# Cached keys and values read four tokens to a partition in a decode attention stage

## The edit

A page of 128 tokens is now read as 32 groups of four neighbouring tokens, one group of 8 KB to a partition, so that a page lies on 32 partitions, and four pages of a quad lie on the four quarters of one buffer. A column block of the buffer then holds one token of each group, of all four pages. The scores come out in that order of tokens, and the bias is computed, stored and read in the same order. A quad's keys are waited for together and loaded again together. The store of the bias becomes 64 transfers instead of 16, its first half one part earlier. The page table is loaded in its own order.

```diff
@@ -2627,21 +2627,24 @@
                         sp.dma_start(idx[:], io["page_table"].rearrange("b n -> (b n)").rearrange("(j p) -> p j", p=P),
                                      allow_slow_non_contiguous=True).then_inc(indexed, 16)
                     elif (j, i) == (0, 1):
-                        for e in range(2):
-                            half = g.pages[:].rearrange("o (b n e) -> o b n e", b=NSEQ, e=2)[:, :, :, e]
-                            sp.dma_start(half, io["page_table"][:, e * (NPG // 2):(e + 1) * (NPG // 2)].unsqueeze(0),
-                                         allow_slow_non_contiguous=True).then_inc(listed, 16)
+                        sp.dma_start(g.pages[:], io["page_table"].rearrange("b n -> (b n)").unsqueeze(0)).then_inc(listed, 16)
                         for name, dst in (("after", after), ("upto", upto), ("new_mask", bias_n)):
                             sp.dma_start(dst[:], io[name]).then_inc(const, 16)
-                    elif (j, i) == (EARLY - 1, 0):
-                        for x in range(2):
-                            sp.wait_ge(read, x + 1)
-                            for c in range(x * NSEQ, (x + 1) * NSEQ):
-                                sp.dma_start(bias_past[c].rearrange("h g t -> g h t"), out[:, c, :]).then_inc(stored, 16)
+                    elif (j, i) in ((EARLY - 2, 1), (EARLY - 1, 0)):
+                        store_bias(1 - i)
+
+                def store_bias(part):
+
+                    sp.wait_ge(read, part + 1)
+                    for c in range(part * NSEQ, (part + 1) * NSEQ):
+                        e, x = divmod(c, 2)
+                        for t in range(4):
+                            dst = bias_past[2 * e + t % 2, :, x, t // 2].rearrange("h n g -> n h g")
+                            sp.dma_start(dst, out[:, c, t * ROWS:(t + 1) * ROWS]).then_inc(stored, 16)
 
                 over_tiles(sp, load, special)
-                sp.wait_ge(stored, 32 * NSEQ)
-                sp.wait_ge(listed, 32)
+                sp.wait_ge(stored, 128 * NSEQ)
+                sp.wait_ge(listed, 16)
 
             @block.gpsimd
             def _(pool):
@@ -2704,7 +2707,8 @@
                         e, x = divmod(c, 2)
                         own = lft[e // 4][:, e % 4, x * HG:(x + 1) * HG, :].rearrange("p g h -> p (g h)")
                         behind = tot[1][:, e, x * HG + 1:(x + 1) * HG + 1, :].rearrange("p g h -> p (g h)")
-                        nc.tensor.matmul(work[:, c % NSEQ, :], own, after[:], start=True, stop=False)
+                        nc.tensor.matmul(work[:, c % NSEQ, :].rearrange("p (x g) -> p x g", x=4), own,
+                                         after[:].rearrange("p (g x) -> p x g", x=4), start=True, stop=False)
                         mm = nc.tensor.matmul(work[:, c % NSEQ, :], behind, g.ones[:], start=False, stop=True)
                     mm.then_inc(summed, 1)
 
@@ -2761,7 +2765,7 @@
                     dve.wait_ge(gated, j * 2 + (i + 2))
                     dve.wait_ge(branch, j * 2 + (i + 3))
                     if isinstance(j, int) and (j, i) == (EARLY - 1, 0):
-                        dve.wait_ge(stored, 32 * NSEQ)
+                        dve.wait_ge(stored, 128 * NSEQ)
                     nc.vector.tensor_tensor(blocks_of(out), blocks_of(gate[:]), acc[1][:, :, 0:TB], ALU.mult)\
                         .then_inc(mixed, 1)
                     dve.wait_ge(mixed, j * 2 + (i + 2))
@@ -2823,7 +2827,7 @@
         kt = [[g.mem_kt[:].rearrange("p a k -> p (a k)").rearrange("p (x c k) -> p x c k", x=2, c=PAIRS),
                g.mem_v[:].rearrange("p a k -> p (a k)").rearrange("p (x c k) -> p x c k", x=2, c=PAIRS)],
               [g.sb(ctx, f"d_kt{par}", [P, 2, PAIRS, P]) for par in range(2)]]
-        ring = [g.sb(ctx, f"d_ring{x}", [P, QUAD, 2, P]) for x in range(2)]
+        ring = [g.sb(ctx, f"d_ring{x}", [P, 2, QUAD, P]) for x in range(2)]
         p_new = g.sb(ctx, "d_p_new", [P, TS])
         pt = g.sb(ctx, "d_pt", [P, 2, P])
         nm, lp, cr = ([g.sb(ctx, f"d_{x}{e}", [P, PIECES]) for e in range(2)] for x in ("nm", "lp", "cr"))
@@ -2882,23 +2886,29 @@
                     return nc.values_load_multi_w_load_instructions(g.pages[0:1, ds(c * CH, CH)], engines=(mybir.EngineType.SP,),
                                                                     min_val=0, max_val=keys.shape[0] - 1)[1]
 
+                def load(dst, src, page, s, ok):
+
+                    half, i = divmod(s, QUAD)
+                    sp.dma_start(dst[i * ROWS:(i + 1) * ROWS, half * QUAD:(half + 1) * QUAD, :],
+                                 src[page].rearrange("(g x) h d -> g x (h d)", x=QUAD)).then_inc(ok[s], 16)
+
                 first = pages(0)
                 for s in range(CH):
-                    sp.dma_start(k_in[:, s, :], keys[first[s]].rearrange("t h d -> t (h d)")).then_inc(k_ok[s], 16)
+                    load(k_in, keys, first[s], s, k_ok)
                 with sp.Fori(0, CHUNKS - 1) as c:
                     ahead, now = pages(c + 1), pages(c)
                     for half in range(2):
+                        sp.wait_ge(k_turned, c * CH + (half + 1) * QUAD)
                         for s in range(half * QUAD, (half + 1) * QUAD):
-                            sp.wait_ge(k_turned, c * CH + (s + 1))
-                            sp.dma_start(k_in[:, s, :], keys[ahead[s]].rearrange("t h d -> t (h d)")).then_inc(k_ok[s], 16)
+                            load(k_in, keys, ahead[s], s, k_ok)
                         sp.wait_ge(valued, c * 8 + (4 * half + 4))
                         for s in range(half * QUAD, (half + 1) * QUAD):
-                            sp.dma_start(v_in[:, s, :], values[now[s]].rearrange("t h d -> t (h d)")).then_inc(v_ok[s], 16)
+                            load(v_in, values, now[s], s, v_ok)
                 final = pages(CHUNKS - 1)
                 for half in range(2):
                     sp.wait_ge(valued, 8 * (CHUNKS - 1) + 4 * half + 4)
                     for s in range(half * QUAD, (half + 1) * QUAD):
-                        sp.dma_start(v_in[:, s, :], values[final[s]].rearrange("t h d -> t (h d)")).then_inc(v_ok[s], 16)
+                        load(v_in, values, final[s], s, v_ok)
                 sp.wait_ge(k_turned, NSEQ * NPG)
                 sp.dma_start(w_last, io["w_fox_o"].rearrange("(k p) c -> p k c", p=P)).then_inc(last_ok, 16)
                 for s in range(2):
@@ -2912,9 +2922,9 @@
                         pool.wait_ge(pturned, step_of((half - 2) * QUAD + QUAD - 1) + 1)
                     for pp, par in SETS:
                         row = ROWS * (2 * pp + par)
-                        src = bias_past[2 * b + par, 4 * pp:4 * pp + 4, 2 * QUAD * x:2 * QUAD * (x + 1)]\
-                            .rearrange("i g t -> i (g t)").unsqueeze(1).broadcast_to([4, LSEQ, 2 * QUAD * PAGE])
-                        pool.dma_start(ring[x][row:row + ROWS].rearrange("r m k t -> r (m k t)"), src).then_inc(biased[x], 16)
+                        src = bias_past[2 * b + par, 4 * pp:4 * pp + 4, x]\
+                            .rearrange("i y n g -> i (y n g)").unsqueeze(1).broadcast_to([4, LSEQ, 2 * QUAD * PAGE])
+                        pool.dma_start(ring[x][row:row + ROWS].rearrange("r y m t -> r (y m t)"), src).then_inc(biased[x], 16)
 
                 def raw_half(j, x):
                     if j or x:
@@ -2961,7 +2971,9 @@
                 def turn(u, i):
                     n = u * QUAD + i
                     s = n % CH
-                    pe.wait_ge(k_ok[s], 16 * (n // CH + 1))
+                    if i == 0:
+                        for page in range(QUAD):
+                            pe.wait_ge(k_ok[s + page], 16 * (n // CH + 1))
                     if n >= 2:
                         pe.wait_ge(kt_ok, n - 1)
                     for c in range(PAIRS):
@@ -2978,7 +2990,7 @@
                     else:
                         half, m = divmod(b * (PIECES - 1) + v - 1, QUAD)
                         for x in range(2):
-                            mm = nc.tensor.transpose(ptp[:, k % 2, x, :], ring[half % 2][:, m, x, :], g.ident[:])
+                            mm = nc.tensor.transpose(ptp[:, k % 2, x, :], ring[half % 2][:, x, m, :], g.ident[:])
                     mm.then_inc(pturned, 1)
 
                 def scores(k):
@@ -3008,7 +3020,9 @@
                         for x, (pp, par) in enumerate(SETS):
                             if v:
                                 n = u * QUAD + 2 * y + par
-                                pe.wait_ge(v_ok[n % CH], 16 * (n // CH + 1))
+                                if (y, x) == (0, 0):
+                                    for page in range(QUAD):
+                                        pe.wait_ge(v_ok[n % CH + page], 16 * (n // CH + 1))
                             values = v_in[:, n % CH, pp * 2 * P:(pp + 1) * 2 * P] if v else g.v_s[0:TS, pp * 2 * P:(pp + 1) * 2 * P]
```

(12 more changed lines are left out.)

## The program it belongs to

```python
past_k = cache_fox_k[page_table].reshape(db, past_len, H_F, D_F)      # 8 x 4096 x 8 x 64, fp32
past_v = cache_fox_v[page_table].reshape(db, past_len, H_F, D_F)
past_lf = cache_fox_logf[page_table].reshape(db, past_len, H_F)
...
c_all = lax.cumsum(lf_all, axis=1)
fo = fox_attention(fq, c_all[:, offset:], offset, k_all, v_all, c_all)
...
s = jnp.einsum('bqhd,bkhd->bhqk', qi, k, preferred_element_type=F32) * scale
s = s + ci.astype(F32).transpose(0, 2, 1)[..., None] - ckT
p = jax.nn.softmax(s, axis=-1)
return jnp.einsum('bhqk,bkhd->bqhd', p.astype(v.dtype), v)
```

## Where the time went without the edit

| what | before |
|---|---|
| time, median of three | 3419.07 us |
| profiled execution, its own time | 3422.63 us |
| its span | 3420.8 us |
| TensorE matmuls busy | 3124.2 us (91%) |
| VectorE busy | 1241.9 us (36%) |
| ScalarE busy | 975.8 us (29%) |
| GpSimd busy | 930.0 us (27%) |
| DMA, mean over the span | 108 GB/s |

### Profiler output for the unedited kernel

The page is one execution under the profiler, slowest core; times in us unless marked ns, Lnnn a source line. Parts: engine busy times, 40 slices in busy tenths (PEclk is TensorE's granted clock), DMA queues, the critical chain, the costliest instruction groups (busy, mean ns, idle before and its releaser), DMA issues. The chain is left out here.

```text
span 3420.8 us, 60114 instructions
## 1 busy us (share of the span) xinstructions
PE 3124.2 (91%) x22058; PEld 2828.8 (83%) x22058; DVE 1241.9 (36%) x2305; ACT 975.8 (29%) x1945; POOL 930.0 (27%) x825
## 2 busy tenths in 40 slices
PE   7999998996987998688999899999795999998997
PEld 6999998996886998456888666666595999998997
DVE  6433333334207333464200123222355433333335
ACT  5333332001101112354000244434326333332002
POOL 0444442333220221022111112112072444442331
PEclk9999999998998999899999999999897999999998
DMA  6222224211111111301111499998533222214212
GB/s 223 76 75 75 75 82 148 95 56 37 31 45 51 50 38 60 124 26 43 46 50 37 127 301 296 299 305 285 189 111 102 76 75 75 75 63 171 96 58 79
DMA packets 312589, 369.96 MB, mean 108 GB/s; under 512 B 24608, under 2 KB 209388, under 8 KB 311156
## 3 DMA queue, kind: packets, MB, share of 16 engines
q1 hardware_dynamic: 301012, 352.12, 31.7%
q0 software_dynamic: 11424, 15.76, 1.7%
HBM read 321.58 MB, written 46.20 MB: 108 GB/s over the span
## 5 line engine op out<-in xcount | busy, mean ns | idle before, releaser
L798 PE MATMUL u_b<-xc_hi_f,u_w_hi 128*128 128x272 f32 x2464 | 718.5, 292 | 33.7 <-DVE br L897 13.5
L798 PE MATMUL u_b<-xc_hi_f,u_w_lo 128*128 128x272 f32 x2464 | 716.3, 291 | 0.0
L798 PE MATMUL u_b<-xc_lo_f,u_w_hi 128*128 128x272 f32 x2464 | 712.8, 289 | 0.0
L798 PEld LDWEIGHTS u_b<-xc_hi_f,u_w_hi 128*128 128x128 f32 x2464 | 467.2, 190 | 35.4 <-issue 35.3
L798 PEld LDWEIGHTS u_b<-xc_lo_f,u_w_hi 128*128 128x128 f32 x2464 | 468.2, 190 | 0.0
L798 PEld LDWEIGHTS u_b<-xc_hi_f,u_w_lo 128*128 128x128 f32 x2464 | 467.0, 190 | 0.0
L767 POOL TENSOR_TENSOR u_w_lo<-br,u_w_hi 128x512 fp32r<-128x512 f32 x231 | 299.2, 1320 | 335.5 <-ACT u_w_hi L819 335.5
L897 DVE TENSOR_TENSOR br<-br,u_b 128x272 f32<-128x272 f32 x440 | 184.5, 436 | 552.1 <-PE u_b L798 546.6
L831 ACT COPY br<-u_b 128x272 f32<-128x272 f32 x352 | 126.5, 386 | 424.6 <-PE u_b L798 423.4
L1079 DVE SCALAR_TENSOR_TENSOR br<-f_acc,br 128x1092 f32 x80 | 103.5, 1294 | 323.9 <-PE f_acc L211 323.9
L2968 PEld LDWEIGHTS d_ktp<-ident_sb,br 128*128 128x128 f32 x1024 | 117.3, 145 | 82.3 <-DMA br<-cache_fox_k 45.5
(11 more groups left out here) (441 smaller groups left out, 6335.7 us busy)
## 6 DMA issues: line engine op xcount, KB each, us to landing
br<-cache_fox_k SPq DMA_DIRECT2D x256, 256.0 KB, 5.6
br<-cache_fox_v SPq DMA_DIRECT2D x256, 256.0 KB, 6.5
hid_d<-br SPq DMA_DIRECT2D x44, 544.0 KB, 3.2
mem<-w_ffn_down SPq DMA_DIRECT2D x80, 256.0 KB, 2.9
mem<-w_out SPq DMA_DIRECT2D x24, 512.0 KB, 4.1
mem<-w_ffn_gate SPq DMA_DIRECT2D x11, 1024.0 KB, 5.6
br<-w_ffn_up SPq DMA_DIRECT2D x11, 1024.0 KB, 5.5
br<-w_ffn_gate SPq DMA_DIRECT2D x11, 1024.0 KB, 5.7
```

The source lines that it names most:

```text
L798: mm = nc.tensor.matmul(dst, wt[:, q, k, :], src[:, q, k, :], start=(k == 0 and x == 0 and q not in (3, 6)), stop=(k == H - 1 and x == 2), ...
```

## Measured

The kernel now needs 5.4% more time.

The kernel became slower: 3604.93 us (median; 3599.40 to 3610.91) against 3418.89 us, a ratio of 1.054 (95% interval 1.0525 to 1.0556), that is 186 us more. The profiled execution took 3599.40 us, its span is 3597.6 us.

The account below looks back on a forecast made before the run. The prediction took DMA and TensorE, close together, to bound the cached-attention stage. At about 240 GB/s, 134.5 MB would take 560 us instead of 450, +110 us on 3418.89 us; it forecast 3525 us, range 3388 to 3605.

Parts of the forecast that it names:

- What bounds the stage: Cached-attention stage: DMA 0.92 busy, TensorE 418 of 450 us; faster transfers return some 32 us, slower ones cost full length.
- The lower rate of the quarter: Page loads in the cached-attention stage: rate falls by a fifth, to about 240 GB/s, 560 us instead of 450, +110 us.
- The reason given for halting at a fifth: Page loads: half the rate would add 400 us and more, but landing times hold queueing and a quad's quarters are queued together.
- The hint itself: Bias loads on a quarter of the partitions: 6.4 us for 128 KB, where twice the bytes needed 5.6 to 6.5 us.
- The prediction's estimate by that figure: Cached-attention stage: 32 partitions reach 8 of 16 ports, near 218 GB/s; about 617 us, +167 us.
- the rival: Cached-attention stage: quarters overlap, 8 KB pieces beat 2 KB, key and value waits go; about 3390 us; chance of faster 0.27.
- the hope behind longer pieces: Page loads: 8 KB pieces move faster than 2 KB ones, part of the case for about 3390 us.
- Waiting for a whole quad: Key reloads in the cached-attention stage: now wait for a whole quad, pointing to slower as well; no size given.
- The bias store: Bias store: 16 to 64 issues at 0.6 us, some 38 us of SyncE time; half starts a tile earlier, should hide.

## Review

### Why the prediction was right on the side and short on the size

The main cause: a page that lands on 32 neighbouring partitions holds the DMA engines half again as long for each byte, in a stage that the DMA engines nearly filled already. While at work on the pages, that is per time of its packets, an engine moved 20.9 GB/s before the change and 13.9 GB/s after it; the stage moved 299 GB/s before and 224 GB/s after, with the engines busy all the time; 511 us of stage became 686 us. With only the landing put back to all 128 partitions the kernel took 3457 us instead of 3605 us: 148 of the 186 us.

The forecast was 3525 us, within 3388 to 3605 (the 110 us of its sum on top of 3419 would be 3529); measured were 3604.93 us. The direction and its reason were right. That the median still falls inside the range is luck: it lies 0.07 us below the upper end, and two of the four times lie above it.

- **What bounds the stage: right for the loss, incomplete for the gain.** The prediction read that DMA (0.92 busy) and TensorE (418 of 450 us busy) stood close together, so that a gain was capped at some 32 us and a loss came in full. The loss did come in full. It overlooked a third limit: SyncE, which issues the loads, waited for only 4.1 of 440 us before the change. With the same number of issues no kernel came out clear below the 3419 us of before, the one with each page on all partitions and the waits of before included (3420 us). With one transfer of 1 MB for four neighbouring pages, 8 KB pieces on all 128 partitions and a quarter of the issues, the kernel took 3399 us, 20 us less; SyncE then waited 210 of 440 us. How much of the 20 us comes from fewer issues was not taken apart.
- **The lower rate of the quarter: right in kind, too small.** The prediction took the bias loads, 128 KB on 32 partitions in the time that 256 KB needed elsewhere, as a hint of a lower rate, and guessed a loss of a fifth: 240 GB/s, 560 us for 134.5 MB, +110 us. Two terms of that sum were off, the rate above all. It was 222 GB/s over the stage, a quarter below the 297 of before. And 134.5 MB are the bytes of a stretch of 450 us, while the stage of 511 us moves some 152 MB. At the guessed 240 GB/s these take 633 us, +122; at the measured 222 GB/s they take the 685 us that the stage lasted, +174. So the rate, guessed too high, hid some 52 us, and the stage, taken too short, some 12. The reason given for halting at a fifth, that the four pages of a quad on different quarters overlap, did not keep the rate up: with four quarters queued one behind another an engine still lost a third of its speed. The hint itself was no proof: the bias loads come by another queue, and no run tells why they were slow.
- **Which partitions, not how many.** Spread over every fourth partition, 32 pieces of 8 KB a page, the kernel took 3481 us and an engine moved 21.4 GB/s, as before. On 64 neighbouring partitions, two tokens to each, it took 3633 us at 13.0 GB/s, in one run. The slow forms send the first two pages of a quad to the lower 64 partitions and the last two to the upper 64. By the order of issue, then, the transfers of one moment mostly write one half of the partitions; this is argued, and the trace doesn't show the ports themselves. The Trainium skill, SBUF — State Buffer, section Door 1, says that partitions 0 to 31 and 0 to 63 reach the same 8 of 16 ports, with an asymptote near 218 GB/s. The rates lie near it, 224 GB/s for the change and 211 GB/s on 64 partitions in the stretch from 1950 to 2400 us, the bias and weights in them, though the one run on 64 was 6% below the other. The prediction's estimate by that figure, +167 us for the stage, was nearer than the +110 us that was taken; it too counts the bytes of 450 us alone.
- **The length of the pieces: the rival falls.** With the page on the quarter but in pieces of 2 KB the kernel took 3607 us, and an engine at work moved 12.9 GB/s against 13.9 with 8 KB. So longer pieces didn't cost the time. The fastest form had 8 KB pieces on all 128 partitions (23.2 against 20.9 GB/s for an engine at work before), but its transfers were also four times as large, so the hope behind longer pieces is neither refuted nor shown.
- **Waiting for a whole quad: named, but given no price.** The prediction said only that the later reload of keys points the same way. With the landing put back and the quad-wide waits and reloads kept, the kernel took 3457 us; with waits and reloads for single pages as well it took 3420 us, 0.9996 of the kernel before (0.9986 to 1.0007). Those 37 us are measured at the faster landing. They show as no further term of the change itself: there the DMA engines never stop (busy share 1.01 over the stage), though the quarter with waits for single pages was not run. They appear because SyncE has no slack for them: with the landing put back it waits 41 us for whole quads, with the waits of before 1.9 us. With a quarter of the issues the same quad-wide waits go with the fastest kernel. That it hangs on the slack is read from the traces; no run changes the issues alone. The layout forces the wait on the keys: a transpose of a column block takes one token of every group from all four pages.
- **The bias store: right.** Its 64 issues of about 0.6 us were spread over 45 us instead of 10, and the stage began 4 us later; with landing and waits of before, and the new store kept, no loss is measured.

Left open: the run on every fourth partition stayed 25 us above the one on all partitions, with the waits of the code alike and its DMA engines idle a fifth of the stretch. Its issues took 0.47 us instead of 0.33 and SyncE waited for only 16 of 440 us, so SyncE's issuing is the likely reason, but no run tests it.

### What to carry to other kernels

Before a load is cut into longer pieces on fewer partitions, look at which partitions the transfers in flight write together: neighbouring quarters or halves cost a third of an engine's speed here, and queueing all four quarters one after another did not win it back. Long pieces on all 128 partitions, in one transfer for four pages, were the fastest form. A layout that mixes several loads in one operand also turns their waits into one wait. With 256 KB to a load that cost 37 us once the landing was put back; with 1 MB to a load the same waits cost nothing that shows. So read the waits of the engine that issues the loads beside the busy shares: one that hardly waits is a limit, and SyncE has no busy share in the profile.

### What the runs showed of the hardware that was not expected

A DMA share of 1.02 at 224 GB/s and one of 0.92 at 299 GB/s stand for the same 16 engines: the busy share says that an engine holds a transfer, not that it moves it at full speed. MB divided by the busy time of the queue tells the two apart (13.9 against 20.9 GB/s). The issue of a load has a price that hangs on where it lands: 0.33 us for a page on all partitions, 0.32 us on a quarter, 0.47 us on every fourth partition or on 64 neighbours. And a page on 64 neighbouring partitions was slower than one on 32 (3633 against 3605 us), by one run.
